# The experts' rows scattered as three bf16 parts with a 0/1 matrix made from spread positions

### What is the reference?

```python
def moe(x, w_r, b_r, w1, b1, w2, b2):
    xt = x.reshape(B * T, D)
    logits = xt.astype(F32) @ w_r.astype(F32) + b_r.astype(F32)
    top_v, top_i = lax.top_k(logits, TOP_K)                  # 4 of 32 experts
    gw = jax.nn.softmax(top_v, axis=-1)
    combine = jnp.sum(jax.nn.one_hot(top_i, N_EXPERTS) * gw[..., None], axis=1)
    out = jnp.zeros_like(xt)
    for e in range(N_EXPERTS):
        hdn = xt @ w1[e] + b1[e]                             # w1[e]: 1024 x 2048
        gate = jnp.minimum(hdn[:, :D_FF_EXPERT], SWIGLU_LIMIT)
        up = jnp.clip(hdn[:, D_FF_EXPERT:], -SWIGLU_LIMIT, SWIGLU_LIMIT)
        act = (up + 1.0) * gate * jax.nn.sigmoid(SWIGLU_ALPHA * gate)
        out = out + combine[:, e:e + 1] * (act @ w2[e] + b2[e])   # w2[e]: 1024 x 1024
    return out
```

### Which lines change?

The first step keeps its old scatter. For all later ones, `wpick`, its transposes and its copy are gone. Once, in the first step, the positions and shares of all tokens are turned into rows by expert and cut into three bf16 parts (`routes`). In each step TensorE spreads the expert's row of positions and of shares over the slots (`choose`), DVE compares the positions with each slot's number (`pickT`, 0 or 1, bf16), and the shares that are picked are summed to one share for each slot (`y_share`). ACT and DVE cut `y` times its share into three bf16 parts, and the scatter multiplies each part by `pickT`. The last expert's scatter stays in float32 with `wpickT`, which DVE now makes by multiplying the spread shares by `pickT`. Some semaphores are merged, the shares are kept for one round alone, and the first matmuls of the program, which only warm up, read 96 columns in place of 128.

```diff
 DVE, once, in the first step
+            dve.wait_ge(turned, 2)
+            high, mid, remains, low = route_cut
+            link(dve.tensor_copy(high[:], bank[3][0:2 * NE, 0:T]))
+            for r in range(MAX_ROUNDS):
+                dve.tensor_scalar(slot_col[:, r * NE:(r + 1) * NE], ones_b[:, 0:NE], bank[3][:, HALF - 1:HALF],
+                                  float(CAP * r), ALU.mult, ALU.add)
+            dve.memset(slot_col[:, MAX_ROUNDS * NE:STEPS], 1.0)
+            link(dve.tensor_tensor(remains[:], bank[3][0:2 * NE, 0:T], high[:], ALU.subtract))
+            link(dve.tensor_copy(mid[:], remains[:]))
+            link(dve.tensor_tensor(low[:], remains[:], mid[:], ALU.subtract))
+            for q, part in enumerate((high, mid, low)):
+                for j in range(2):
+                    ins = dve.tensor_copy(routes[NE * q:NE * (q + 1), j, :], part[NE * j:NE * (j + 1), :])
+            ins.then_inc(routes_ready, 1)
             for r in range(1, MAX_ROUNDS):
                 later_places(r)
-                make_shares(r)
 DVE, each step
-                dve.wait_ge(slots_free, i * SLOTS + EARLY_SLOT + 1)
-                for t, rows in TILES:
-                    ins = dve.tensor_scalar(wpick[0:rows, t, :], slot_no[0:rows, :],
-                                            pos[0:rows, t, bass.ds(i, 1)], share[0:rows, t, bass.ds(i, 1)],
-                                            ALU.is_equal, ALU.mult)
-                ins.then_inc(wpick_ready, 1)
...
                 if not last:
                     make_xgT(i + 1, gathered_turned)
+                dve.wait_ge(choice_made, i + 1)
+                dve.tensor_scalar(pickT[:], bank[0][:, 0:T], slot_col[:, bass.ds(i, 1)], None, ALU.is_equal
+                                  ).then_inc(choice_taken, 1)
+                dve.wait_ge(choice_taken, i * 2 + 1)
+                dve.scalar_tensor_tensor(out=wpickT[:], in0=bank[1][:, 0:T], scalar=1.0, in1=pickT[:], op0=ALU.mult,
+                                         op1=ALU.mult, accum_out=y_share[:]).then_inc(choice_taken, 1)
                 if not last:
                     make_b1_pick(i + 1)
+                    dve.wait_ge(choice_taken, i * 2 + 2)
+                    dve.wait_ge(y_cut_act, i * 2 + 1)
+                    dve.scalar_tensor_tensor(out=y[:], in0=bank[2][:], scalar=y_share[:], in1=y_parts[0], op0=ALU.mult,
+                                             op1=ALU.subtract).then_inc(y_cut_dve, 1)
+                    dve.wait_ge(y_cut_act, i * 2 + 2)
+                    dve.tensor_tensor(y_parts[2], y[:], y_parts[1], ALU.subtract).then_inc(y_cut_dve, 1)
 ACT, each step
-                act.wait_ge(wpick_turned, i + 2)
-                act.wait_ge(spread, i * 2 + 2)
-                act.wait_ge(h_added, i + NT + 2)
-                act.activation(wpickT[:], bank[0][:, 0:T], ACT.Copy).then_inc(wpickT_ready, 1)
                 act.wait_ge(slots_free, (i + 1) * SLOTS)
                 if not last:
-                    act.activation(y[:], bank[2][:], ACT.Copy).then_inc(y_ready, 1)
+                    act.wait_ge(choice_taken, i * 2 + 2)
+                    act.activation(y_parts[0], bank[2][:], ACT.Copy, scale=y_share[:]).then_inc(y_cut_act, 1)
+                    act.wait_ge(y_cut_dve, i * 2 + 1)
+                    act.activation(y_parts[1], y[:], ACT.Copy).then_inc(y_cut_act, 1)
 TensorE
+            def turn_routes():
+
+                pe.wait_ge(xgT_ready, 1)
+                for j, table in enumerate((pos, share)):
+                    for t, rows in TILES:
+                        pe.matmul(bank[3][NE * j:NE * (j + 1), t * P:t * P + rows], table[0:rows, t, 0:NE],
+                                  ident[0:rows, 0:rows], start=True, stop=True, skip_group_check=True)
+                pe.matmul(bank[3][:, HALF - 1:HALF], slot_no[:], ident[:, 0:1], start=True, stop=True,
+                          skip_group_check=True).then_inc(turned, 1)
+
+            def choose():
+
+                for j in range(2):
+                    for m in range(2):
+                        ins = pe.matmul(bank[j][CAP * m:CAP * (m + 1), 0:T], b1_pick[0:PARTS * NE, :],
+                                        routes[0:PARTS * NE, j, :], start=True, stop=True, skip_group_check=True)
+                ins.then_inc(choice_made, 1)
+
+            def scatter_parts():
+
+                for c in range(KD // 2):
+                    for q in range(PARTS):
+                        for m in range(2):
+                            r, b = slice(CAP * m, CAP * (m + 1)), KD // 2 * m + c
+                            ins = pe.matmul(residual(b), y_parts[q][r, c * P:(c + 1) * P], pickT[r, 0:SEQ], start=False,
+                                            stop=False, skip_group_check=True)
+                ins.then_inc(spread, 1)
+
+            def scatter_parts_samples():
+
+                for c in range(KD // 2):
+                    for q in range(PARTS):
+                        for m in range(2):
+                            r = slice(CAP * m, CAP * (m + 1))
+                            at_c = (0 if m else T) + c * NS
+                            ins = pe.matmul(bank[2 * m][:, at_c:at_c + NS], y_parts[q][r, c * P:(c + 1) * P],
+                                            pickT[r, SEQ:T], start=(q == 0), stop=(q == PARTS - 1), skip_group_check=True)
+                ins.then_inc(spread, 1)
 TensorE, each step
@@ -1575,6 +1632,7 @@
                         pe.wait_ge(steps_ready, 1)
                         samples_in()
                         turn_first_wpick()
+                        turn_routes()
...
                 if started:
                     pe.wait_ge(wpickT_ready, 1)
-                pe.wait_ge(y_ready, i + 1)
-                scatter()
+                    scatter()
+                    pe.wait_ge(h_added, NT + 1)
+                else:
+                    pe.wait_ge(y_cut_dve, i * 2)
+                    scatter_parts()
                 pe.wait_ge(gmin_ready, i + 1)
                 if started:
-                    pe.wait_ge(h_added, NT + 1)
-                scatter_samples()
+                    scatter_samples()
+                else:
+                    scatter_parts_samples()
...
+                if started:
+                    pe.wait_ge(routes_ready, 1)
                 if not (tail and phase == LAST - 1):
                     gather(i + 1)
-                pe.wait_ge(wpick_ready, i + 2)
                 pe.wait_ge(h_added, i + NT + 2)
-                for t, rows in TILES:
-                    ins = pe.transpose(bank[0][:, t * P:t * P + rows], wpick[0:rows, t, :], ident[0:rows, 0:rows])
-                ins.then_inc(wpick_turned, 1)
                 pe.wait_ge(actT_ready, i + 1)
                 for j in range(W2_SLOTS):
-                    if j == TURN_AT and not (tail and phase == LAST - 1):
-                        turn_gathered(i + 1)
+                    if j == TURN_AT:
+                        choose()
+                        if not (tail and phase == LAST - 1):
+                            turn_gathered(i + 1)
```

More of the change, by code:

```diff
@@ L121, in decode_step @@
                       ("expert_pick", [P, STEPS], BF16), ("vecT", [P, N_VECTOR_ROWS + KD]), ("pos", [P, NT, STEPS]),
-                      ("share", [P, NT, STEPS]), ("eps_col", [P, 1]), ("sumsq", [P, NT]),
+                      ("share", [P, NT, NE]), ("slot_col", [P, STEPS]), ("y_share", [P, 1]), ("eps_col", [P, 1]), ("sumsq", [P, NT]),
                       ("table_junk", [1, 1]), ("rms", [P, NT]), ("rstd", [P, NT]), ("n_steps", [P, 4], I32),
@@ L130, in decode_step @@
                       ("pwT", [P, KD, T]), ("end_of_w_pp", [P, 192]))
-        (h, b1_parts, y, ident, ones_b, before_b, slot_no, expert_pick, vecT, pos, share, eps_col, sumsq,
+        (h, b1_parts, y, ident, ones_b, before_b, slot_no, expert_pick, vecT, pos, share, slot_col, y_share, eps_col, sumsq,
          table_junk, rms, rstd, n_steps, x_parts, xs_parts, pT, gmin, uclip, sig, actT, xgT, pick, wpick, wpickT,
@@ L142, in decode_step @@
         partial = at(where["wpickT"], "partial", [P, T])
+        y_parts = [at(where["actT"] + 4 * HALF // 2 * q, f"y_part{q}", [P, HALF], BF16) for q in range(2)]
+        routes, pickT, y_low = row(where["h"] + 4 * 2 * D, where["h"] + 4 * 3 * D,
+                                   ("routes", [P, 2, T], BF16), ("pickT", [P, T], BF16), ("y_low", [P, HALF], BF16))
+        y_parts = [t[:] for t in (*y_parts, y_low)]
+        route_cut = [at(where[name], f"route_cut{q}", [2 * NE, T], dt) for q, (name, dt) in
+                     enumerate((("gmin", BF16), ("uclip", BF16), ("sig", F32), ("actT", BF16)))]
         past_wr = at(XGT, "past_wr", [P, DL])
@@ L237, in decode_step @@
         mult_ready = sem("mult_ready")
[L238 to L242, removed]
+        sq_ready = sem("sq_ready")
+        ss_made = sem("ss_made")
+        headrms_ready = sem("headrms_ready")
+        headrstd_ready = sem("headrstd_ready")
```

(73 more changed lines are left out.)

### What did one profiled run look like?

How to read it: one execution, slowest core, us unless ns; L and a number is a source line. 1 busy time by engine, 2 the same in 40 slices (tenths; PEclk the granted TensorE clock), 3 DMA queues, 4 the chain that set the end, 5 groups by cost and what they waited for, 6 DMA issues and landing times.

```text
span 1073.2 us, 14429 instructions
## 1 busy us (share of the span) xinstructions
PE 1047.9 (98%) x5874; PEld 493.4 (46%) x5874; DVE 271.8 (25%) x755; ACT 166.0 (15%) x298; POOL 17.4 (2%) x26
## 2 busy tenths in 40 slices
PE   9999999999999999999999999999999999999997
PEld 7873544444444444444444444434444333334466
DVE  6673611111111111111111111111111111111143
ACT  3631411111111110011111011111111011001134
POOL 1100200000000000000000000000000000000001
PEclk9999999999999999999999999999999999999999
DMA  9976899999999999999999999999999999999931
GB/s 328 379 289 245 316 423 431 428 431 429 429 431 431 426 428 431 431 433 432 431 429 429 429 429 427 431 429 430 431 432 434 431 431 431 431 423 428 423 142 41
DMA packets 28667, 426.97 MB, mean 398 GB/s; under 512 B 4480, under 2 KB 5504, under 8 KB 10200
## 3 DMA queue, kind: packets, MB, share of 16 engines
q1 hardware_dynamic: 28632, 426.45, 94.2%
HBM read 424.61 MB, written 1.43 MB: 397 GB/s over the span
## 4 chain that ended last, share of the span: by engine, by line
PE 81%; DMA 18%; DVE 1%; ACT 0%; issue 0%; SPq 0%; ACTq 0%
PE bank L1592 31%; PE bank L1628 18%; DMA ring<-in_w 17%; PE bank L1499 5%; PE bank L1259 4%; PE bank L1480 3%; PE bank L1703 3%; PE bank L1340 3%; PE bank L1526 2%; PE bank L1608 2%; PE bank L1491 2%; PE bank L1272 1%; PE bank L1615 1%; PE bank L1570 1%; PE bank L1426 1%; PE bank L1483 1%
## 5 line engine op out<-in xcount | busy, mean ns | idle before, releaser
L1592 PE MATMUL bank<-ring,xgT 128*64 128x512 f32 x2040 | 445.7, 593 | 13.5 <-DMA ring<-in_w 13.3
L1592 PEld LDWEIGHTS bank<-ring,xgT 128*64 128x64 f32 x2040 | 146.1, 137 | 294.3 <-issue 266.0
L1628 PE MATMUL bank<-ring,actT 128*64 128x512 f32 x1024 | 233.6, 599 | 0.4 <-ACT actT L692 0.4
L1140 DVE TENSOR_SCALAR wpick<-slot_no,pos,share 128x128 f32<-128x128 f32 (+1 forms) x96 | 27.1, 339 | 378.6 <-PE bank L1592 378.6
L1628 PEld LDWEIGHTS bank<-ring,actT 128*64 128x64 f32 x1024 | 68.0, 136 | 115.0 <-issue 110.6
L690 ACT ACTIVATE sig<-gmin 128x512 f32<-128x512 f32 x32 | 20.1, 630 | 438.6 <-DVE gmin L1146 438.6
L1078 DVE TENSOR_TENSOR xgT<-bank,vecT 128x512 f32<-128x512 f32 x32 | 22.1, 691 | 208.8 <-PE bank L1491 208.0
L1499 PE MATMUL bank<-wpickT,y 64*128 64x256 f32 x528 | 66.2, 390 | 0.5 <-ACT y L706 0.5
L1499 PEld LDWEIGHTS bank<-wpickT,y 64*128 64x128 f32 x528 | 48.3, 187 | 31.6 <-issue 26.0
L703 ACT ACTIVATE y<-bank 128x512 f32<-128x512 f32 x31 | 18.5, 597 | 227.3 <-PE bank L1628 227.3
L1146 DVE TENSOR_SCALAR gmin<-bank 128x512 f32<-128x512 f32 x32 | 22.1, 692 | 106.3 <-PE bank L1592 106.3
(11 more groups left out here) (289 smaller groups left out, 614.3 us busy)
## 6 DMA issues: line engine op xcount, KB each, us to landing
ring<-in_w SPq DMA_DIRECT2D x53, 4096.0 KB, 33.9
ring<-in_w SPq DMA_DIRECT2D x85, 2048.0 KB, 31.1
w_in<-in_w_in SPq DMA_DIRECT2D x3, 2048.0 KB, 13.3
w_out<-in_w_out SPq DMA_DIRECT2D x1, 4096.0 KB, 23.9
w_pg<-in_w_pg SPq DMA_DIRECT2D x4, 1024.0 KB, 23.6
w_in<-in_w_in SPq DMA_DIRECT2D x3, 512.0 KB, 6.9
h<-in_x_prompt SPq DMA_DIRECT2D x1, 1024.0 KB, 8.7
w_pp<-in_w_pp SPq DMA_DIRECT2D x1, 1024.0 KB, 9.1
```

The costliest lines, as they stand in the source:

```text
L1140: ins = dve.tensor_scalar(wpick[0:rows, t, :], slot_no[0:rows, :], pos[0:rows, t, bass.ds(i, 1)], share[0:rows, t, bass.ds(i, 1)], ALU.is_ ...
L1592: ins = pe.matmul(bank[part][r, :], xgT[:, (k % FOUR) * W1_QUADS + k // FOUR, :], w[:, c:c + HALF], start=False, stop=(k == W1_SLOTS - 1), ...
L1628: ins = pe.matmul(bank[2][CAP * m:CAP * (m + 1), :], actT[:, half:half + CAP], pair[:, c:c + HALF], start=(f == 0), stop=(f == FF // P - 1 ...
```

### How long did it take before?

| what | value |
| --- | --- |
| time, median of 3 runs | 1075.96 us (1074.65 to 1076.16) |
| span of the profiled execution | 1073.2 us |
| TensorE matmul busy | 1047.9 us, 98% |
| DVE, ACT busy | 271.8 us, 166.0 us |
| DMA | 426.97 MB, mean 398 GB/s |
| chain that ended last | TensorE 81%, DMA 18%, DVE 1% |

### Faster or slower?

Run time went up by 0.82%.

The changed kernel takes 1084.53 us (1083.37 to 1084.78, 4 runs) against 1075.31 us: slower by 9.2 us, ratio 1.0082, interval 1.0068 to 1.0095. The span of the profiled execution is 1083.0 us, 9.8 us more than before.

The account below looks back on a forecast made before the run. The stream of weights, not TensorE, was taken to bound the expert loop; only the stretch behind the last ring wait counted. There -1.5 + 1.2 - 1.04 + 0.7, about -0.7 us, led to 1075.2 us, range 1073.0 to 1077.6.

Parts of the forecast that it names:

- The loop is bound by the stream, and time saved on TensorE in the middle comes back as waiting: Loop over experts: one expert's 12.58 MB takes 29.2 us at 431 GB/s; a TensorE needing less only waits longer.
- Three scatters lie behind the last wait, and the tail gains 0.7 us: TensorE alone from 959.64 us: 18 matmuls of one W1, two whole experts, three scatters; sum about -0.7 us.
- the step that failed: Expert 0: DVE's route copies ahead of gmin hold TensorE up 2 to 2.5 us; queued transfers were expected to cover it.
- the way to slower that it named: Expert 0: if the ring's refill moved with TensorE's delay, the end would be at 1078.3 us; slower had chance 0.16.

### Why was the prediction wrong?

The main cause of the 9.2 us is that the stream of weights, which bounds the kernel, itself fell behind, in two ways. The first expert started 1.7 us later, ended 5.0 us later and gave its slots of the ring back late while little was queued: by 180 us the ring's queue had moved 59.38 MB in place of 61.28, some 4.4 us at 430 GB/s. And the loop's longer code was loaded anew on its passes, 57 instruction packets in place of 28: at the end of the stream the busy share of the DMA engines stood at about half for 10.2 us in place of 5.4. The first was tested in the kernel before, by holding up its first expert alone: 5.15 us there made it 7.1 us slower. That the packets are how the code delays the stream was read off eight kernels and not tested alone. The changed kernel left the ring for the last time in front of the 30th expert's second half of W1 at 965.56 us, the kernel before at 956.41 us: 9.15 us later, of 9.8 us in the span. With 16 matmuls of each expert's samples' scatter left out, which took away 20 packets and TensorE's waits at two of the loop's three turns (its jumps back to the start) and left the step at 26.9 us, the kernel took 1081.06 us, 3.5 us less. With some of DVE's work in the first expert moved ahead of a wait it took 1082.66 us, 1.9 us less, and the last wait for the ring ended 1.4 us earlier. With both and a longer warm-up it took 1078.77 us.

- **The loop is bound by the stream, and time saved on TensorE in the middle comes back as waiting: right.** A step without a wait for the ring fell from 27.57 us to 26.86 us, yet where the ring is waited for experts follow each other at 29.2 us in the kernel before, and ten of them took 295.24 us in the changed one; the wait for the ring rose from 13.3 to 15.4 us.
- **Three scatters lie behind the last wait, and the tail gains 0.7 us: wrong in size.** The prediction took 959.64 us for the end of the last wait, but that was only where the stretch of the chain that it read began; the wait ended at 956.41 us, with 32 matmuls to come, not 18. The parts' scatter takes 1.32 us (1001.14 to 1002.46 us) where 1.42 was forecast, the samples' about 0.4 us where 1.18 was forecast. But TensorE then waits 0.69 us in every step for DVE's gmin, a wait that the longer scatter had hidden. And the 32 matmuls behind the last ring wait took 8.8 us in place of 7.09, with TensorE's granted clock at 0.94 over the stretch of 960 to 988 us. From the last ring wait to the first matmul of the gate the changed kernel takes 77.4 us (965.56 to 1042.95), the kernel before 76.8 (956.41 to 1033.20): the gain became a loss of 0.6 us.
- **The first expert: the step that failed.** The prediction saw that DVE's new copies stand ahead of gmin, put the delay at 2 to 2.5 us, and expected the queued transfers to cover it. Its own terms, 5 us of small operations against 3.32 us of idle time, make 1.7 us, and the waits for gmin did come to 1.7 us (0.66 and 1.04). But 1.7 us of a later start and 1.7 us of new matmuls that turn the routes stood in no sum, so the expert ended 5.0 us late. And the transfers did not cover it, so even the way to slower that it named, priced at 1078.3 us, was too small. The median landing of 33.9 us for the 4096 KB transfers, on the page of the profile before, belongs to the full queue later on; from 140 to 170 us a transfer lands 10.0 us after its issue, and the rate falls to 22 GB/s in one slice at 153 us. In the kernel before, the first expert alone made 5.15 us late by 12 added matmuls brought 1081.88 us against 1074.80 us, one new wait at a turn and nine more instruction packets among it.
- **Not in the prediction: the loop's code.** An expert went from 157 to 174 matmuls in the trace, and the instruction queue from 28 packets to 57. At three jumps back to the loop's start TensorE stood for 2.8 to 3.7 us with nothing to release it, and the 64 matmuls behind took 15.1 to 16.5 us in place of 13.9, at a granted clock of 0.88 over the stretch of 400 to 428 us. Ten experts took 295.24 us with two such turns and 292.08 us without. The waits themselves did not let the stream run dry: from 180 to 1020 us the ring's queue kept the DMA engines busy at 100.1%, and at 100.2% in the kernel before. What grew with the code was the end of the stream, where the engines' busy share stands at about half: with 26 or 28 instruction packets that took 4.8 to 5.4 us, with 37 packets 6.0 to 6.6 us, with 57 packets 10.2 to 10.8 us, for the same weights. TensorE went on with the late part of the stream and not with the early one: its last wait for the ring ended 9.15 us late, where the full rate ended only 4.2 us later than before. The Trainium skill, page "Runtime: NRT & Kernel Launch", section "Instruction fetch mechanics", says that a taken branch to a page of code outside the window that is held makes the sequencer fetch that page before it goes on. The waits at the turns agree with it. The same section of the Trainium skill speaks of a window of two pages, with 256 instructions in a page, and also of room for 2048 instructions on TensorE. Here, in the kernel before, TensorE ran a loop of five experts anew from 400 to 540 us without one packet in the instruction queue: 785 matmuls in the trace (157 for each expert), each with its weight load, 1570 instructions without the waits. That fits the room and not the window, and there the measurement decides. The changed kernel, with 870 matmuls, loaded nine packets in the same stretch:

```profile
q1 hardware_dynamic: 2774, 59.93, 100.0%
q8 instruction: 9, 0.15, 0.4%
```

- **Not in the prediction: the warm-up.** With 96 columns in place of 128 it takes 2.55 us in place of 3.36, and the first 56 projection matmuls take longer (after, then before):

```profile
4.99 15.37 PE L1290 MATMUL bank<-xT,w_in 128*128 128x264 f32 x56 [1.34 <-DMA w_in<-in_w_in]
```

```profile
4.92 13.79 PE L1272 MATMUL bank<-xT,w_in 128*128 128x264 f32 x56 [0.44 <-DMA w_in<-in_w_in]
```

  This is nearly all of the 1.7 us later start. With 10 matmuls in place of 7 the first expert started 1.0 us earlier, but the time, 1083.64 us, was not told apart; a lower clock later in the first expert, 0.79 from 147 to 155 us, took it back. What the warm-up is worth at the end stays open.

Open too is the rest. With the prompt's scatter cut to one part as well, no turn has a wait and the instruction queue moves 26 packets; the profiled execution was still 2.9 us above the kernel before in its span, 2.3 us of it at the ring, with a first expert 3.3 us late. The median, 1079.59 us, was no better than the 1078.77 us with one such turn and 37 packets left, so what the last turn costs is not shown by the times.

### What carries over to other kernels?

Where a stream of weights sets the time, ask for every engine that frees its buffers whether it stops even once, and look up how deep the queue is at that moment, not in the median of the run: here a stop while the queue was shallow came out at the end, and stops with some 34 us queued left the DMA engines busy. Look at how the stream ends, too: a last stretch at half the busy share is a delay that the rate in the middle does not show. Count the instructions that a change adds to a loop's body, and read the instruction queue's packets and the waits with no releaser at the loop's turns before and after. When the end of a chain is read, start well ahead of the wait in question, so that its first row is a wait and not the edge of the stretch.

### What did the runs show of the hardware?

- Whether a loop's turn brings a wait does not depend on the loop's body alone: in the kernel before, the same loop with 12 more matmuls ahead of it waited 3.49 us at its first turn, and the instruction queue went from 28 packets to 37. The 12 matmuls moved the loop in the program and also made it start 5 us later; which of the two it was is not shown.
- The stretch at the end of the stream in which the DMA engines are about half busy grew with the instruction packets of the run: 4.8 and 5.4 us with 26 and 28, 6.0 to 6.6 us with 37, 10.2 to 10.8 us with 57.
- Waits of 1.4 us for the ring (the kernel before) were never followed by slower matmuls. After waits of 2.1 us the 32 matmuls took 7.09 us in some cases and 8.78 us in others (both within the run with fewer matmuls in the loop). So a shorter step, which waits longer for the same transfer, can pay for it in clock.
